# Long convolutions of a hybrid encoder layer: taps and spectra made per turn in two half-size buffers, every part of a turn at a fixed place relative to it

**Profile.** One profiled execution on the slowest core, in us unless ns is written; L12 is line 12 of the kernel. 1 busy time (PEld: TensorE's weight loads), 2 busy tenths in 40 slices (PEclk: granted clock), 3 DMA queues, 4 the chain that ended last, 5 costly groups with the idle time before them and its releaser, 6 DMA issues. The chain is left out here.

```text
span 2127.2 us, 25059 instructions
## 1 busy us (share of the span) xinstructions
PE 1903.8 (89%) x9358; PEld 1487.0 (70%) x9358; DVE 1467.7 (69%) x1443; ACT 1164.5 (55%) x1230; POOL 326.5 (15%) x195
## 2 busy tenths in 40 slices
PE   5999899986677877984999999999999999999993
PEld 5899677764666777762777777777777777777772
DVE  4663433225354456326999999999999999999994
ACT  4225424333233223113777777777777777777773
POOL 1224101015333223103001100000000100110010
PEclk8999989997899889996999999999999999999997
DMA  5322112017110273526999999999999999999984
GB/s 178 99 79 91 49 41 78 32 41 209 29 29 21 67 232 95 206 88 224 365 366 376 381 379 376 380 372 384 380 375 379 384 382 372 377 375 387 381 296 139
DMA packets 235608, 504.84 MB, mean 237 GB/s; under 512 B 20503, under 2 KB 51959, under 8 KB 235484
## 3 DMA queue, kind: packets, MB, share of 16 engines
q1 hardware_dynamic: 225036, 482.99, 62.9%
q0 software_dynamic: 10512, 21.05, 4.1%
HBM read 473.00 MB, written 31.00 MB: 237 GB/s over the span
## 5 line engine op out<-in xcount | busy, mean ns | idle before, releaser
L2036 DVE TENSOR_TENSOR we_lo<-w_ring,we_hi 128x2048 fp32r<-128x2048 f32 x380 | 860.5, 2288 | 77.3 <-ACT we_hi L2002 72.3
L2002 ACT ACTIVATE we_hi<-w_ring 128x2048 fp32r<-128x2048 f32 x380 | 724.5, 1914 | 98.8 <-PE bank L246 98.6
L244 PE MATMUL bank<-we_hi,gathered_turned_hi 128*100 128x512 f32 x1024 | 406.9, 397 | 1.4 <-DVE gathered_turned_lo L2040 1.4
L246 PE MATMUL bank<-we_hi,gathered_turned_lo 128*100 128x512 f32 x1024 | 403.2, 394 | 0.0
L245 PE MATMUL bank<-we_lo,gathered_turned_hi 128*100 128x512 f32 x1024 | 402.4, 393 | 0.0
L246 PEld LDWEIGHTS bank<-we_hi,gathered_turned_lo 128*100 128x100 f32 x1024 | 168.5, 165 | 69.6
L244 PEld LDWEIGHTS bank<-we_hi,gathered_turned_hi 128*100 128x100 f32 x1024 | 168.7, 165 | 65.7 <-issue 1.7
L245 PEld LDWEIGHTS bank<-we_lo,gathered_turned_hi 128*100 128x100 f32 x1024 | 168.5, 165 | 65.2
L244 PE MATMUL bank<-we_hi,hidden_turned_hi 128*100 128x512 f32 x512 | 203.8, 398 | 0.0
L245 PE MATMUL bank<-we_lo,hidden_turned_hi 128*100 128x512 f32 x512 | 201.2, 393 | 0.0
L246 PE MATMUL bank<-we_hi,hidden_turned_lo 128*100 128x512 f32 x512 | 201.1, 393 | 0.0
(11 more groups left out here) (277 smaller groups left out, 2735.7 us busy)
## 6 DMA issues: line engine op xcount, KB each, us to landing
w_ring<-in_w_exp_gate SPq DMA_DIRECT2D x64, 2048.0 KB, 13.3
w_ring<-in_w_exp_up SPq DMA_DIRECT2D x64, 2048.0 KB, 13.0
w_ring<-in_w_exp_down SPq DMA_DIRECT2D x64, 2048.0 KB, 14.6
w_raw<-in_w_in SPq DMA_DIRECT2D x68, 256.0 KB, 4.2
gate_rows<-gate_sig SPq DMA_DIRECT2D x16, 400.0 KB, 2.4
sig_pair<-gate_rows SPq DMA_DIRECT2D x8, 800.0 KB, 5.1
hy_conv_rows<-u_conv SPq DMA_DIRECT2D x12, 400.5 KB, 3.4
w_out<-in_w_out SPq DMA_DIRECT2D x8, 512.0 KB, 8.1
```

The source lines that it names most:

```text
L244: nc.tensor.matmul(out, whi, xhi, start=first, stop=False)
L246: return nc.tensor.matmul(out, wlo, xhi, start=False, stop=last)
L2002: act.activation(whi[(2 * k + half) % 4][:, :], ring[k % RING][:, half * HC:(half + 1) * HC], ACT.Copy).then_inc(w_hi, 1)
L2036: nc.vector.tensor_tensor(wlo[u][:, :], ring[k % RING][:, half * HC:(half + 1) * HC], whi[u][:, :].bitcast(F32), ALU.subtract).then_inc(w_ ...
```

**Timings so far.**

| what | value |
|---|---|
| time, median of 3 runs | 2132.84 us (2129.53 to 2133.5) |
| the profiled execution | 2129.29 us, its span 2127.2 us |
| PE busy over the span | 1903.8 us (89%), 9358 matmuls |
| DVE, ACT, POOL busy over the span | 1467.7, 1164.5, 326.5 us |
| stage of the long convolutions | 476.4 to 757 us: PE busy 201.01, DVE 135.12, ACT 87.64, POOL 100.20 us |
| mean granted clock there | 0.85 of full speed (2.4 GHz; the other level is 1.2 GHz) |

**Task.**

```python
a = sin(...)                                   # filter features, (L, 64)
h = (a @ wout).reshape(L, 2, HY_ORDER, HY_WIDTH) * exp(-t * deltas)
kf = rfft(concat([hf[:1] + hb[:1], hf[1:], 0, hb[:0:-1]]))    # one spectrum per order
for o, gate in enumerate((x1, x2)):
    z = gate * (irfft(rfft(z, n=2 * L) * kf[:, o])[:L] + skip[o] * z)
```

**Patch.** The taps and the spectrum are made for each turn, that is for one unit and one order, just as the signal's parts are.

- `hgen` becomes a step of (turn, tile): 48 tiles and not 24, with 256 streamed columns and not 512 (every second block of 128 of `wtaps`). `decay`, `hsum`, `hhi`, `hlo` work on half the columns, twice as often. `kf`, `kfout`, `fwd`, `mul`, `comb` become steps of (turn, half).
- Buffers: the split taps lie in two sets (`hs[i % 2]`) of half the size; `sd` in four of half the size, `ab` in two of half the size, `decay` in three; spectra in two for each length and not four; `z` in four and not two, `v_x1` in two and not one.
- The order: `PLACE` gives each kind of step a place relative to its turn (`hgen` of turn i at i - 2.95, `kf` at i - 1.05, `fwd` at i - 0.25, `inv` at i + 1.5), tiles 0.25 and halves 0.2 apart, and the list is sorted by place. Filter weights (`wsum`, `whi`, `wlo`) are placed for each block of channels in the same way.
- `UNITS` is reordered: turns now come as short, long, long, short (twice), and then long, long, short, short (twice). Before, each group was short, short, long, long.
- SP loads the decay for each turn (16 loads and not 8), and its order changes with it.

```diff
-UNITS = [(1, 0), (1, 1), (0, 0), (0, 1), (1, 2), (1, 3), (0, 2), (0, 3)]
-MADE = [0, 1, 2, 3, 4, 6, 5, 7]
+UNITS = [(1, 0), (0, 0), (0, 1), (1, 1), (0, 2), (0, 3), (1, 2), (1, 3)]
 TURNS = [(4 * g + k, o) for g in range(2) for o in range(2) for k in range(4)]
+PLACE = {"wsum": -3.2, "whi": -3.35, "wlo": -2.65, "hgen": -2.95, "decay": -2.5, "hsum": -2.15, "hhi": -2.05, "hlo": -1.55, "kf": -1.05, "kfout": -0.95,
+         "fold": -0.95, "zt": -0.9, "zhi": -0.85, "zlo": -0.5, "fwd": -0.25, "mul": 0.1, "comb": 0.35, "yt": 0.65, "yhi": 0.75, "ylo": 1.05, "inv": 1.5, "gate": 1.75, "unfold": 2.55}
+PLACE_TILE, PLACE_PART = 0.25, 0.2
...
+    steps = []
+    for j in range(CT):
+        steps += [(j + PLACE[k], (k, j)) for k in ("wsum", "whi", "wlo")]
+    for i, (u, o) in enumerate(TURNS):
+        s = UNITS[u][0]
+        for k in ("hgen", "decay", "hhi", "hlo") + (("hsum",) if s == 0 else ()):
+            steps += [(i + PLACE[k] + t * PLACE_TILE, (k, i, t)) for t in range(MT)]
+        for k in ("kf", "kfout", "fwd", "mul", "comb"):
+            steps += [(i + PLACE[k] + q * PLACE_PART, (k, i, q)) for q in range(PAIRS[s])]
+        if s == 0 and o == 0:
+            steps += [(i + PLACE["fold"] + q * PLACE_PART, ("fold", i, q)) for q in range(2)]
+        steps += [(i + PLACE[k], (k, i)) for k in ("zt", "zhi", "zlo", "yt", "yhi", "ylo", "inv", "gate") + (("unfold",) if s == 0 else ())]
+    return [st for at, st in sorted(steps, key=lambda x: x[0])]
...
-    decay = [sb("decay", [P, 2, MT, P]) for _ in range(2)]
-    ab = sb("taps_ahead_back", [P, 2, 4, P])
-    sd = [sb("taps_sum_diff", [P, 2, 4, P]) for _ in range(2)]
-    hs = [sb(f"taps_{x}", [P, 2, 2, 4, P], F32R) for x in ("hi", "lo")]
-    hs_rest = sb("taps_rest", [96, 2, 4, P], F32R)
+    decay = [sb("decay", [P, 2, MT, P]) for _ in range(3)]
+    ab = [sb("taps_ahead_back", [P, 2, 2, P]) for _ in range(2)]
+    sd = [sb("taps_sum_diff", [P, 2, 2, P]) for _ in range(4)]
+    hs = [[sb(f"taps_{x}", [P, 2, 2, 2, P], F32R) for x in ("hi", "lo")] for _ in range(2)]
+    hs_rest = [sb("taps_rest", [96, 2, 2, P], F32R) for _ in range(2)]
...
-                        nc.tensor.matmul(out, feat[:, t0:t0 + m], wtaps[:, j, :], start=True, stop=False)
-                        last = nc.tensor.matmul(out, feat[0:FILT_HIDDEN, t0:t0 + m], wtaps_lo[:, j, :], start=False, stop=True)
+                        nc.tensor.matmul(out, feat[:, t0:t0 + m], whi, start=True, stop=False)
+                        last = nc.tensor.matmul(out, feat[0:FILT_HIDDEN, t0:t0 + m], wlo, start=False, stop=True)
...
                     if s:
-                        act.wait_ge(decayed, t + 1)
+                        act.wait_ge(decayed, n + 1)
                     else:
-                        act.wait_ge(summed, MT * long_before[u] + i + 1)
-                    if i == 0 and made[u]:
-                        act.wait_ge(kmm, k_before[u])
+                        act.wait_ge(summed, MT * long_before[i] + t + 1)
+                    if i >= 2:
+                        act.wait_ge(kmm, before[i - 1])
...
+            for u in range(4):
                 store_out(u)
-                x2_load(4 + u)
-
-            sp.wait_ge(kmm, k_total)
+                if u < 2:
+                    decay_in(10 + u)
+            for u in range(4, 8):
+                x2_load(u)
+            for i in range(12, 16):
+                decay_in(i)
+
+            sp.wait_ge(kmm, before[len(TURNS)])
```

More of the change, by code:

```diff
@@ L921, in stage_hyena, with earlier, buf, landed @@
     parts = [PAIRS[length(u)] for u, o in TURNS]
[L922 to L928, removed]
-    def turn_of(u, o):
[L932 to L949, removed]
+    before = [sum(parts[:i]) for i in range(len(TURNS) + 1)]
+    long_before = [sum(p == 2 for p in parts[:i]) for i in range(len(TURNS) + 1)]
+    folds_before = [sum(p == 2 and o == 0 for p, (u, o) in zip(parts[:i], TURNS)) for i in range(len(TURNS) + 1)]
+    same = {s: [i for i, (u, o) in enumerate(TURNS) if length(u) == s] for s in range(2)}
+    place = {i: same[s].index(i) for s in same for i in same[s]}
+    which = {u: UNITS[u][1] for u in range(len(UNITS))}
+    def turn_of(u, o):
+        return TURNS.index((u, o))
+    def earlier(u):
+        return UNITS.index((length(u), which[u] - 2))
+    def buf(u):
+        return 2 * length(u) + which[u] % 2
+    def landed(u):
+        return 16 * (which[u] // 2 + 1)
     uses, use_at = [], {}
@@ L960, in stage_hyena @@
         elif st[0] == "fwd":
-            uses += [(f_mul, f_before[st[1]] + q + 1) for q in range(parts[st[1]])]
+            uses.append((f_mul, before[st[1]] + st[2] + 1))
         elif st[0] == "yt":
-            uses += [(yt_lo, y_before[st[1]] + b + 1) for b in range(parts[st[1]])]
+            uses += [(yt_lo, before[st[1]] + b + 1) for b in range(parts[st[1]])]
         elif st[0] == "inv":
@@ L980, in split4, with dec_until @@
         return half.rearrange("p (k c) -> p k c", k=4)
[L982 to L989, removed]
+    def dec_until(i):
+        return sum(48 if parts[x] == 2 else 32 for x in range(i % 3, i + 1, 3))
     def z_src(i):
@@ new lines, in _ @@
+                    s, n = length(TURNS[i][0]), before[i] + q
+                    pool.wait_ge(f_mul, n + 1)
+                    A, B = prodA[n % 2], prodB[n % 2]
+                    r0, r1, i0, i1 = YPUT[s][q]
+                    nr, ni = YLEN[s][q]
+                    a = 1 if q == 0 else 0
+                    nc.gpsimd.tensor_tensor(y[:, r0:r1], A[:, 0, 0:nr], B[:, 1, 0:nr], ALU.subtract)
+                    nc.gpsimd.tensor_tensor(y[:, i0:i1], B[:, 0, a:a + ni], A[:, 1, a:a + ni], ALU.add).then_inc(y_out, 1)
+                elif st[0] == "unfold":
@@ L1187, in _ @@
                     for c in range(2):
                         out = bank(st)[:, c, 0:f]
-                        x, k, cols = int(s == 0 and q != c), 2 * c + o, slice((2 * q + c) * f, (2 * q + c + 1) * f)
-                        for i in range(2):
-                            three_passes(nc, out, hs[0][:, i, x, k, :], hs[1][:, i, x, k, :], ahead[s][:, 0, i, cols], ahead[s][:, 1, i, cols],
-                                         i == 0, False)
-                        last = nc.tensor.matmul(out, hs_rest[0:rest, x, k, :], ahead_rest[s][0:rest, cols], start=False, stop=True)
+                        x, cols = int(s == 0 and q != c), slice((2 * q + c) * f, (2 * q + c + 1) * f)
@@ L1194, in _ @@
+                        for t in range(2):
+                            three_passes(nc, out, hi[:, t, x, c, :], lo[:, t, x, c, :], ahead[s][:, 0, t, cols], ahead[s][:, 1, t, cols], t == 0, False)
+                        last = nc.tensor.matmul(out, hr[0:rest, x, c, :], ahead_rest[s][0:rest, cols], start=False, stop=True)
                     last.then_inc(kmm, 1)
@@ L1226, in _ @@
                     pe.wait_ge(zt_lo, i + 1)
-                    for q in range(PAIRS[s]):
-                        free(st, q)
-                        for c in range(2):
-                            out = bank(st, q)[:, c, 0:f]
-                            x, cols = int(s == 0 and q != c), slice((2 * q + c) * f, (2 * q + c + 1) * f)
-                            for t in range(2):
-                                three_passes(nc, out, zt[0][:, 2 * x + t, :], zt[1][:, 2 * x + t, :], ahead[s][:, 0, t, cols], ahead[s][:, 1, t, cols],
-                                             t == 0, False)
-                            last = nc.tensor.matmul(out, zt_rest[0:rest, x, :], ahead_rest[s][0:rest, cols], start=False, stop=True)
-                        last.then_inc(fmm, 1)
+                    free(st)
+                    for c in range(2):
+                        out = bank(st)[:, c, 0:f]
+                        x, cols = int(s == 0 and q != c), slice((2 * q + c) * f, (2 * q + c + 1) * f)
+                        for t in range(2):
+                            three_passes(nc, out, zt[0][:, 2 * x + t, :], zt[1][:, 2 * x + t, :], ahead[s][:, 0, t, cols], ahead[s][:, 1, t, cols],
+                                         t == 0, False)
+                        last = nc.tensor.matmul(out, zt_rest[0:rest, x, :], ahead_rest[s][0:rest, cols], start=False, stop=True)
+                    last.then_inc(fmm, 1)
                 elif st[0] == "yt":
@@ L1348, in _ @@
         def _(dve):
-            nc.vector.memset(hs_rest[:, :, :, :].bitcast(F32), 0.0).then_inc(pads, 1)
+            for k in range(2):
+                nc.vector.memset(hs_rest[k][:, :, :, :].bitcast(F32), 0.0).then_inc(pads, 1)
             dve.wait_ge(f_hi, 1)
@@ L1375, in _ @@
-                    dve.wait_ge(hg, t + 1)
-                    dst = sd[t % 2] if s else ab
-                    d = decay[made[u] % 2][0:m, 0:r, i, :].unsqueeze(2).broadcast_to([m, r, 4, P])
-                    nc.vector.tensor_tensor(dst[0:m, 0:r, :, :], bank(("hgen", u, i))[0:m, 0:r, :].rearrange("p r (q c) -> p r q c", q=4), d,
+                        dst = sd[n % 4]
+                        if n >= 4:
```

(15 more changed lines are left out.)

308 lines of the change are left out of this document (144 added, 164 removed).

**Forecast.** PE sets the stage's length, losing time to waits and a low clock. Start 484.9, work 13.9 + 168.6, head 10, waits 26, clock 8, drain 6.3, barrier 0.9 give 718.6 against 758.2: 39.6 us less, 2091 us, range 2064 to 2118.

**Effect.** The kernel now needs 2.9% less time.

The changed kernel takes **2070.25 us** (median of 4 runs, 2069.83 to 2070.69) beside 2132.9 for the kernel before in the same session: a ratio of 0.971, 95% interval 0.9697 to 0.9723, 62.6 us less. So the whole gain is in the stage of the long convolutions.

The account below looks back on a forecast made before the run.

Parts of the forecast that it names:

- The mechanism: Long-convolution stage: taps begin three turns early, so spectra no longer wait for the last tap split; such waits were 39.6 us.
- The step from 2089.7 to 2091: Final time: 2129.3 us profiled less 39.6 gives 2089.7; for a profile 3.5 us below the runs' median, 2091 was said.
- PE's work: PE in the convolution stage: 182.5 us against 171.2, as tap matmuls with exposed loads cost 11.3 more.
- rival A: Tap matmuls on PE: loads hidden, taps cost 17.3 us, 22.6 less, time about 2068 us; chance 0.18.
- The head: Stage start up to the end of row -1: 13.9 us of PE work plus 10 us allowed for ACT splits and half clock.
- Waits and clock: PE's rows: 2 us of waits in each of 13 rows, 26 us, and three clock falls at 2.5 us, 8 us.
- What is late next: PE's rows: a bank, since `gate` stands between two `decay` steps on DVE; 0.7 us in two rows, about 3 in another.
- The drain: Stage end: a 10 us chain behind the last short `fwd`, 6.3 of it uncovered, plus barrier 0.9 us.
- B: Tap splits on DVE beside POOL work: each of 48 costs 0.5 us more, 24 us, time 2115 us; chance 0.15.
- C: `gate` ahead of `decay` on DVE: every row waits and the clock falls; at 5 us a row 2153 us; chance 0.12.
- D: Whole kernel: nothing measurable, within 0.2%, rows waiting just about 3.2 us, time 2130 us; chance 0.03.
- the loads for the merge: Loads on SP for the next stage: some 13 us, covered by about 17 us remaining after the last spectrum; nothing counted.

Follow-up runs that it names:

- experiments 1 and 3: Two runs against the changed kernel: the first places the filter steps half a row later, 2129.66 us; the second keeps one set of split taps, not two, 2106.6 us.
- experiment 2: The changed kernel with the order of units of before (short, short, long, long): 2081.36 us.
- experiment 7: The changed kernel, with POOL making each sum and difference of a long turn's full tap tiles twice, once into an unread tile: 2078.62 us.
- experiment 4: The changed kernel, with the second matmul of each tap pair contracting 128 rows, not 64, the added rows being zeros: 2055.66 us.
- experiment 5: The kernel before, with only the second tap matmul changed to contract 128 rows, 64 of them zeros: 2122.82 us.

**Why the prediction was right, step by step.**

**The mechanism held.** Taps that begin three turns early take PE's waits for `taps_rest` away; experiments 1 and 3 show that the places and the second buffer are both needed, experiment 2 that the order of the units gives 11 of the 62.6 us, in the drain and in the waits for banks. The clock follows from the waits, as the stretch around 531 us in the earlier trace rows suggested: after none of the remaining waits (up to 1.2 us) is the granted clock below full in the windows from 560 to 680, while waits of 2.2 us in experiment 7 were followed by 3 us at half clock.

**The sum, term by term.** The merge was forecast for 718.6 us and began at 700.45. (The step from 2089.7 to 2091 does not follow: 3.5 us on top make 2093.2. The range holds the result either way.)
- *PE's work*: the tap matmuls are 0.22 and 0.31 us apart in a wide pair and 0.21 in a narrow one, where I had taken 0.31 for each wide one and 0.21. The choice between the bounds was about right in size, but the reason was another than the one I read from the row: the load is exposed by the pair of 128 and 64 rows (experiment 4). All work in the rows takes 168.9 us where I counted 164.9: the transforms are 0.129 us apart on the mean and not 0.125, the transposes 0.112 and not 0.102. I had put rival A, hidden loads, at 2068, near what was measured; that is chance, since the loads are not hidden in this kernel.
- *The head*: row 0 was forecast for 508.8 us and began at 507.55. Right.
- *Waits and clock*: this is the mis-sized term, "2 us a row for 13 rows, 26 us" and "three at 2.5 us, 8". From 507.55 to the end of the last forward transform, about 687.4, pass 179.9 us. PE waits for 10.9 us of them, in fifteen waits of at most 1.21 us, and nothing went to the clock: 10.9 us and not 34. I had reckoned 3 us for the rows with folds and two sums on POOL. The 164.9 us of work that I counted there are the 168.6 of the sum less the 3.7 that lie behind it.
- *What is late next*: a bank, as I had it, that `decay` empties. But "`gate(r-1)` stands between two `decay` steps" is only the smaller part (4.9 us by the trace). The larger one, `zlo` in front of the first `decay` tile, I walked past, because I asked when `zlo` is needed and not what stands behind it.
- *The drain*: 13.05 us from 687.4 to the merge, where I counted 10.9. Here the clock did fall: behind a wait of 2.24 us the matmuls of the last `inv` are 0.23 us apart, and it takes 3.3 us where I had 1.6:

```profile
693.62 0.57 PE L244 MATMUL bank<-back,y_turned_hi 128*128 128x272 f32 x1 [2.24 <-issue]
693.99 0.43 PE L245 MATMUL bank<-back,y_turned_hi 128*128 128x272 f32 x1
694.21 0.43 PE L246 MATMUL bank<-back,y_turned_lo 128*128 128x272 f32 x1
```

Together: head 1.25 and waits with clock 23.1 less, work 4.0 and drain 2.15 more: the 18.2 us by which the forecast was too late. So the mechanism was right and the size was not: I had put waits and clock at three times what they cost, and so the result lies below the likeliest part of the range.

**The rivals.** B's mechanism is there: a split takes 2.54 us where POOL has no gap and 0.68 where it is free, and experiment 7 shows its price. It did not come to 0.5 us a split: only three of the sixteen large splits of the stage took over 2 us. C's `gate` makes waits of 0.4 to 1.4 us, far from the 3.2 us a row from which it would have decided. D's point was not near. That the loads for the merge stay hidden held, with some 5 us to spare (the last of them issued by 687.6, 7.7 us to land, needed at 700.45).

**What to carry to other kernels.**

When a step is moved on an in-order engine, list what stands behind it and which buffer that frees, not only who reads the step's own result: a split that nobody waited for cost more than the gate that I had looked at. A wait in the trace need not be cover for work on the engine that waits: in experiment 5 PE waited as long as before, and still the time fell by nearly all that PE saved. That PE starts the chain it waits for would explain it and was not tested; try the cheaper work before writing it off. And look at why a load is exposed before taking it as a cost: here zeros in the unused rows bought 14.6 us.

**What was not expected of the hardware.**

- With equal contracted rows (128 and 128) a load of 0.19 us is hidden and matmuls of 256 columns go 0.12 to 0.13 us apart; with 128 and 64 in turn they go 0.22 and 0.31 apart, and 512 columns 0.43 against 0.23. A load of 73 rows between loads of 128 is hidden too (0.12 to 0.13 apart).
- A DVE split with two SBUF inputs made next to no progress while POOL worked without a gap: it ended 0.55 us after POOL's last operation, whether that was 2.0 or 3.3 us after the split's start, and takes 0.68 us alone. In the earlier trace rows and once in the kernel after (a split of 2.95 us at 511.81) it went ahead of a later POOL operation, which then took longer; what decides whose turn it is, no run here shows.
- Waits of PE of 2.2 us in experiment 7 and in the drain were followed by matmuls 0.22 to 0.23 us apart, the half clock; fifteen waits of up to 1.21 us between 507 and 687 us were not.
